# First inputs of three stages loaded, and weights split, in the stage before

## What was changed

Buffers for the first inputs of three stages are taken on the other side of the on-chip memory while the stage before runs, and are loaded there. For sparse attention these are the first query tiles, all keys, the index weights and constants; for the output product all weights, which are also split, and two input tiles; for the MLP the first input group and two weight blocks, the first of which is also split. The raw buffer of `w_o` shrinks from eight row blocks to four that are used in turn. Stages take their memory alternately from the left and the right side, and all stages' events are made at the start. The whole file lost one level of indentation, which is left out here.

```diff
+class Memory:
+    def sb(self, name, shape, dt=FP32):
+        return self.stack.enter_context(self.nc.sbuf_tensor(name, shape, dt, side=self.side))
...
 def prompt_forget_phase(nc, mem, ev, d, own, ahead):
...
             load(h, 0, SEQ, ev("kq_in", h % 2), ev("v_in", h % 2))
+            if h == 2:
+                ahead.load(sp)
...
+class SparseInputs:
+    def load(self, sp):
+        ev, d = self.ev, self.d
+        sp.dma_start(self.adm[:, :], d["consts"][:, C_ADM:C_ADM + P]).then_inc(ev("adm_in"), 16)
+        sp.dma_start(self.ident[:, :], d["consts"][:, C_ID:C_ID + P]).then_inc(ev("ident_in"), 16)
+        for a in range(2):
+            sp.dma_start(self.join[a * HD:(a + 1) * HD, :], d["consts"][0:HD, C_ID:C_ID + HD]).then_inc(ev("join_in"), 16)
+        sp.dma_start(self.selq[:, :], d["consts"][:, C_SELQ:C_SELQ + self.QG]).then_inc(ev("selq_in"), 16)
+        self.load_q(sp, "head", 0, 0)
+        self.load_q(sp, "index", 0, self.FIRST)
+        for q in range(4):
+            self.load_k(sp, q)
+        for h in range(HI):
+            src = d["iw_s"][0:SEQ, h:h + 1].rearrange("(n j a) h -> a j (n h)", j=self.QG, a=2)
+            for a in range(2):
+                dst = self.iw[h * self.QG:(h + 1) * self.QG, :, :, a].rearrange("p t i -> p (t i)")
+                sp.dma_start(dst, src[a], allow_slow_non_contiguous=True).then_inc(ev("iw_in"), 16)
...
 def prompt_sparse_phase(nc, mem, ev, d, own, ahead):
...
-        sp.dma_start(adm[:, :], d["consts"][:, C_ADM:C_ADM + P]).then_inc(ev("adm_in"), 16)
-        load_q("head", 0, 0)
-        load_k(0)
         rel = d["rel_t"]
         sp.dma_start(near[:, :, :], bass.AP(tensor=rel.tensor, ...)).then_inc(ev("near_in"), 16)
-        sp.dma_start(ident[:, :], d["consts"][:, C_ID:C_ID + P]).then_inc(ev("ident_in"), 16)
...
-        load_v(0)
         load_q("head", 1, 1)
-        load_q("index", 0, indexed[0])
-        for q in range(1, 4):
-            load_k(q)
+        for q in range(4):
             load_v(q)
...
 def sample_attend_phase(nc, mem, ev, d, own, ahead, sparse):
...
         load_small(0)
         for n in range(2, NKQ):
             load_k(n)
+        if sparse:
+            ahead.load_tiles(sp)
+            for k in range(ahead.RAW):
+                ahead.load_w(sp, k)
...
         for n in range(NQ4):
             load_v(n)
...
+            if sparse and n % 4 == 3 and ahead.RAW <= n // 4 + 1 < KD:
+                ahead.load_w(sp, n // 4 + 1)
...
                 if b + 2 < DB:
                     keys(b + 2, 0, G)
+                ahead.split_hi(act, b)
...
             finish(b)
+            if sparse:
+                ahead.split_lo(nc.vector, b)
...
+class OutInputs:
+    RAW = 4
+    def load_tiles(self, sp):
+        sp.dma_start(self.ident[:, :], self.d["consts"][:, C_ID:C_ID + P]).then_inc(self.ev("const_in"), 16)
+        for t in range(2):
+            sp.dma_start(self.mx[t][:, :], self.d["mixed"][t * P:(t + 1) * P, :]).then_inc(self.ev("m_in", t), 16)
+    def load_w(self, sp, k):
+        if k >= self.RAW:
+            sp.wait_ge(self.ev("w_split"), k - self.RAW + 1)
+        sp.dma_start(self.raw[k % self.RAW][:, :], self.d["w_o"][0, k * P:(k + 1) * P, :]).then_inc(self.ev("w_in", k % self.RAW), 16)
...
 def out_phase(nc, mem, ev, d, own, ahead):
...
-        sp.dma_start(ident[:, :], d["consts"][:, C_ID:C_ID + P]).then_inc(ev("const_in"), 16)
         load(0)
...
-        for k in range(KD):
-            sp.dma_start(w[:, k, :], d["w_o"][0, k * P:(k + 1) * P, :]).then_inc(ev("w_in", k), 16)
         load(1)
...
+            if t == 8:
+                for i in range(ahead.RAW0):
+                    ahead.load_w(sp, i)
+            if t == 9:
...
+                ahead.load_h(sp, 0, 3 * P)
...
-        for k in range(KD):
-            act.wait_ge(ev("w_in", k), 16)
-            act.copy(w_hi[:, k, :], w[:, k, :]).then_inc(ev("w_hi"), 1)
...
+            if t == 12:
+                ahead.split_hi(act)
...
-        for k in range(KD):
-            dve.wait_ge(ev("w_hi"), k + 1)
-            nc.vector.tensor_tensor(w_lo[:, k, :], w[:, k, :], w_hi[:, k, :].bitcast(FP32), ALU.subtract).then_inc(ev("w_split"), 1)
...
+            if t == 12:
+                ahead.split_lo(dve)
...
+class MlpInputs:
+    GT, RAW0 = 3 * P, 2
...
 def mlp_phase(nc, mem, ev, d, own, ahead):
...
+                if i < own.RAW0:
+                    continue
...
-                if n == 0 and b == 0:
-                    load_h(0)
...
-        weights_hi(0)
...
-        weights_lo(0)
```

More of the change, by code:

```diff
@@ new lines, in prompt_forget_phase, with sb, pb, chunks @@
+def prompt_forget_phase(nc, mem, ev, d, own, ahead):
+    def sb(name, shape, dt=FP32):
+        return mem.sb(name + "_fo", shape, dt)
+    def pb(name):
+        return mem.pb(name + "_fo")
+    two = range(2)
+    GT = 4
+    NG = NT // GT
+    KX = HD + 3
+    NQK, NTB, NPR, LAG, FLAG = 2, 3, 3, 2, 5
+    k1 = [sb(f"k1_{i}", [P, SEQ], F32R) for i in two]
+    k2 = [sb(f"k2_{i}", [P, SEQ], F32R) for i in two]
+    q1 = [sb(f"q1_{i}", [P, SEQ], F32R) for i in two]
+    q2 = [sb(f"q2_{i}", [P, SEQ], F32R) for i in two]
+    v = [sb(f"v_{i}", [P, NT, P], F32R) for i in two]
+    ident = sb("ident", [P, P])
+    caus = sb("caus", [P, P])
+    ident_r = sb("ident_r", [P, P], F32R)
+    caus_r = sb("caus_r", [P, P], F32R)
+    join = sb("join", [P, HD])
+    probs = [sb(f"probs{i}", [P, GT, SEQ]) for i in two]
+    p_hi = [sb(f"p_hi{i}", [P, BANK], F32R) for i in range(NPR)]
+    p_lo = [sb(f"p_lo{i}", [P, BANK], F32R) for i in range(NPR)]
+    outT = [sb(f"outT{i}", [P, BANK]) for i in two]
+    mixed = [sb(f"mix{i}", [P, GT, HD]) for i in two]
+    cmax = [sb(f"cmax{i}", [P, 4]) for i in range(4)]
+    nmax = [sb(f"nmax{i}", [P, 1]) for i in range(4)]
+    sums = [sb(f"sums{i}", [P, GT, 2]) for i in two]
+    rinv = [sb(f"rinv{i}", [P, 2 * GT]) for i in two]
+    ps_s = [pb(f"ps_s{i}") for i in range(NQK)]
+    ps_t = [pb(f"ps_t{i}") for i in range(NTB)]
+    ps_o = [pb(f"ps_o{i}") for i in two]
+    ps_f = pb("ps_f")
+    groups = [(h, g if h % 2 == 0 else NG - 1 - g) for h in range(HB) for g in range(NG)]
+    NX = len(groups)
+    def chunks(x):
+        g = groups[x][1]
+        return [(i, c) for i in range(GT) for c in range(g + 1)]
+    def width(x, i, c):
+        return BANK if c < groups[x][1] else (i + 1) * P
+    def blocks(x):
+        return GT * (groups[x][1] + 1)
+    def first(x, kb):
+        return max(0, kb - GT * groups[x][1])
+    def halves(x, i):
+        s = (GT * groups[x][1] + i + 1) * P
+        return [(0, s)] if s <= 1024 else [(0, 1024), (1024, s)]
+    a0, b0, e0 = [], [], []
+    na = nb = ne = 0
+    for x in range(NX):
@@ new lines, in prompt_forget_phase @@
+        na += len(chunks(x))
+        nb += blocks(x)
+        ne += sum(len(halves(x, i)) for i in range(GT))
+    a0.append(na)
+    b0.append(nb)
+    e0.append(ne)
+    ticks = []
+    for x in range(-1, NX):
+        nxt = chunks(x + 1) if x + 1 < NX else []
+        if x < 0:
+            for n, (i, c) in enumerate(nxt):
+                ticks.append(([(0, n, i, c)], None))
+            continue
+        n = 0
+        for kb in range(blocks(x)):
+            upto = min(len(nxt), -(-(kb + 1) * len(nxt) // max(1, blocks(x) - 2)))
+            ticks.append(([(x + 1, m, *nxt[m]) for m in range(n, upto)], (x, kb)))
+            n = upto
@@ new lines, in prompt_forget_phase, with last_block @@
+    ticks += [([], None)] * (FLAG + 3)
+    exps_at, pending = [], []
+    for k, (scores, b) in enumerate(ticks):
+        for x, n, i, c in scores:
+            if c == groups[x][1]:
+                pending += [(x, i, part) for part in range(len(halves(x, i)))]
+        following = ticks[k + 1][1] if k + 1 < len(ticks) else None
+        upto = len(pending) if b is None or (following and following[1] == 0) else 1
+        exps_at.append(pending[:upto])
+        pending = pending[upto:]
+    def last_block(k):
+        return 0 <= k < len(ticks) and ticks[k][1] is not None and ticks[k][1][1] == blocks(ticks[k][1][0]) - 1
@@ new lines, in _, with score, turn, weigh @@
+    @block.tensor
+    def _(pe):
+        def score(x, n, i, c):
+            h, g = groups[x]
+            u, s, w = a0[x] + n, h % 2, width(x, i, c)
+            keys_in(pe, h, g, c)
+            if u >= NQK:
+                pe.wait_ge(ev("logit_out"), u - NQK + 1)
+            t = GT * g + i
+            out = ps_s[u % NQK][:, 0:w]
+            rows, cols = slice(t * P, (t + 1) * P), slice(c * BANK, c * BANK + w)
+            pe.matmul(out, q1[s][:, rows], k1[s][:, cols], start=True, stop=False)
+            mm = pe.matmul(out, q2[s][0:KX, rows], k2[s][0:KX, cols], start=False, stop=c < g)
+            if c == g:
+                mm = pe.matmul(ps_s[u % NQK][:, w - P:w], ident_r[:, :], caus_r[:, :], start=False, stop=True)
+            mm.then_inc(ev("scored"), 1)
+        def turn(x, kb):
+            n = b0[x] + kb
+            pe.wait_ge(ev("probs_out"), e0[x + 1])
```

(305 more changed lines are left out.)

3872 lines of the change are left out of this document (1758 added, 2114 removed).

## The computation

```python
def mixer_sublayer(h, past, w_in, w_o, ...):
    proj = h @ w_in                                   # 1024 -> 2896
    a_q, a_k, a_v, i_q, i_k, i_w, b_q, b_k, b_v, f_z = split(proj)
    out_a = dsa_block(...)   # indexer scores, top 256 keys per query, softmax over those
    out_b = fox_block(...)   # causal attention with cumulated log forget gates
    return concatenate([out_a, out_b]) @ w_o, new_rows

def run_trunk(x, ...):
    x = x + mixer_sublayer(rmsnorm(x, g_attn), ...)
    h2 = rmsnorm(x, g_mlp)
    x = x + square(relu(h2 @ w_up)) @ w_down          # 1024 -> 4096 -> 1024
    return rmsnorm(x, g_final)
```

## Baseline

| | before |
|---|---|
| median of 3 runs | 4416.99 us (4412.74 to 4420.57) |
| the profiled execution's own time | 4417.96 us |
| its span in the trace | 4416.1 us |
| mean granted TensorE clock | 0.938 |
| TensorE matmul busy | 3862.1 us (87%) |
| VectorE busy | 2219.8 us (50%) |
| ScalarE busy | 1849.6 us (42%) |
| HBM over the span | 126 GB/s |

### Profiler output for the unedited kernel

The page is one execution under the profiler, slowest core; times in us unless marked ns, Lnnn a source line. Parts: engine busy times, 40 slices in busy tenths (PEclk is TensorE's granted clock), DMA queues, the critical chain, the costliest instruction groups (busy, mean ns, idle before and its releaser), DMA issues. The chain is left out here.

```text
span 4416.1 us, 58487 instructions
## 1 busy us (share of the span) xinstructions
PE 3862.1 (87%) x21510; PEld 3166.2 (72%) x21510; DVE 2219.8 (50%) x4664; ACT 1849.6 (42%) x3120; POOL 197.2 (4%) x267
## 2 busy tenths in 40 slices
PE   6999988989557888887586679699999999999998
PEld 6899977777534555544264458598998989989887
DVE  5322227777547776774187234253443525435254
ACT  4111116666446667675343232242332424334243
POOL 0000000000011110100100001100000000000000
PEclk9999999999879999998788889899999999999999
DMA  4345434323242211100696746644443444444454
GB/s 137 105 135 151 139 116 107 78 56 86 46 102 47 55 38 37 35 22 18 154 339 219 186 150 203 209 136 162 140 165 125 152 162 144 161 134 159 137 172 143
DMA packets 556547, 558.98 MB, mean 127 GB/s; under 512 B 225922, under 2 KB 457362, under 8 KB 551998
## 3 DMA queue, kind: packets, MB, share of 16 engines
q1 hardware_dynamic: 539666, 500.61, 38.1%
q0 software_dynamic: 16592, 54.55, 4.0%
HBM read 444.70 MB, written 110.36 MB: 126 GB/s over the span
## 5 line engine op out<-in xcount | busy, mean ns | idle before, releaser
L2457 DVE TENSOR_TENSOR w_lo<-w_raw,w_hi 128x2048 fp32r<-128x2048 f32 x192 | 440.2, 2292 | 643.3 <-ACT w_hi L2422 629.2
L2422 ACT CAST w_hi<-w_raw 128x2048 fp32r<-128x2048 f32 x192 | 365.9, 1906 | 568.8 <-PE ps_y L2407 541.6
L2386 PE MATMUL ps_u<-h_hi,w_hi 128*128 128x384 f32 (+1 forms) x1536 | 506.4, 330 | 48.9 <-DMA h_lo<-h2lo 27.2
L2387 PE MATMUL ps_u<-h_lo,w_hi 128*128 128x384 f32 (+1 forms) x1536 | 503.8, 328 | 0.0
L2388 PE MATMUL ps_u<-h_hi,w_lo 128*128 128x384 f32 (+1 forms) x1536 | 503.8, 328 | 0.0
L2405 PE MATMUL ps_y<-w_hi,hid_hi 128*128 128x512 f32 x1088 | 423.5, 389 | 0.5 <-DVE w_lo L2457 0.4
L2407 PE MATMUL ps_y<-w_hi,hid_lo 128*128 128x512 f32 x1088 | 423.4, 389 | 0.0
L2406 PE MATMUL ps_y<-w_lo,hid_hi 128*128 128x512 f32 x1088 | 423.3, 389 | 0.0
L340 PE MATMUL ps_u<-hT_hi,wi_hi 128*128 128x436 f32 (+1 forms) x920 | 337.6, 367 | 16.4 <-DVE hT_lo L469 13.3
L342 PE MATMUL ps_u<-hT_hi,wi_lo 128*128 128x436 f32 (+1 forms) x920 | 333.0, 362 | 0.0
L2386 PEld LDWEIGHTS ps_u<-h_hi,w_hi 128*128 128x128 f32 x1536 | 293.2, 191 | 54.8 <-DMA h_lo<-h2lo 27.6
(11 more groups left out here) (286 smaller groups left out, 7486.4 us busy)
## 6 DMA issues: line engine op xcount, KB each, us to landing
w_raw<-in_w_up SPq DMA_DIRECT2D x96, 1024.0 KB, 5.5
w_raw<-in_w_down SPq DMA_DIRECT2D x96, 1024.0 KB, 4.8
k_rows_b<-in_cache_b_k SPq DMA_DIRECT2D x32, 1024.0 KB, 11.5
v_rows_b<-in_cache_b_v SPq DMA_DIRECT2D x32, 1024.0 KB, 13.6
part_hi<-o_hi SPq DMA_DIRECT2D x68, 218.0 KB, 2.0
part_lo<-o_lo SPq DMA_DIRECT2D x68, 218.0 KB, 2.2
wi_raw<-in_w_in SPq DMA_DIRECT2D x18, 512.0 KB, 4.4
mx<-mixed SPq DMA_DIRECT2D x17, 512.0 KB, 6.4
```

The costliest lines, as they stand in the source:

```text
L2386: pe.matmul(out, w_hi[s][:, c], h_hi[:, k, 0:w], start=(k == 0), stop=False)
L2387: pe.matmul(out, w_hi[s][:, c], h_lo[:, k, 0:w], start=False, stop=False)
L2422: act.copy(w_hi[i % 2][:, :], raw[i % RAW][:, :]).then_inc(ev("w_hi"), 1)
L2457: nc.vector.tensor_tensor(w_lo[i % 2][:, :], raw[i % RAW][:, :], w_hi[i % 2][:, :].bitcast(FP32), ALU.subtract)\
```

## Expected

Stages run one after another, so TensorE's idle time at three stage borders lies on the path to the end. Removing 10 + 20 + 14 + 16 = 60 us and adding 15 gives net 45 us, 4372 us, range 4350 to 4400 us.

## Measured

New time over old: 0.9884, so faster.

| | before | after |
|---|---|---|
| median | 4417.34 us (4 runs, 4412.74 to 4420.57) | 4364.62 us (4 runs, 4356.52 to 4373.07) |
| ratio, 95% interval | | 0.9884, 0.9870 to 0.9899 |
| the profiled execution's own time | 4417.96 us | 4356.52 us |
| its span | 4416.1 us | 4354.7 us |
| mean granted TensorE clock | 0.938 | 0.949 |

What follows compares the result with a forecast made beforehand.

Steps and rivals of the forecast that it cites:

- 60 us removed and 15 added: Whole kernel: idle time removed at three stage borders, 10 + 20 + 14 + 16, against costs in stages carrying early loads; net 45 us.
- 10 for the first score: Head of sparse attention: first score came 16 us after first load; with one table landing of about 6 us left, 10 go.
- 20 of the 29 us in which TensorE then stood idle: Sparse attention's first 44 us: queued inputs will lie ready, but the next tiles' dependent steps remain, so 20 us go.
- 14 us forecast at the border: Start of output product: 20.9 us from first issue to first product; two transposed tiles and splits, about 6 us, remain.
- 11 us given back in the stage that carries the loads: Sample attention: 3 MB ahead of its first values, 16 us of transfer counted half, 8 us; eight weight splits 3 us.
- 16 us forecast at the border: Start of MLP: 16.7 us from first issue to first matmul; input, weights and split all ready, so 16 us go.
- 4 us given back: Output stage: 4 MB cross the tile loads once and one split delays a tile, adding 4 us.
- The way to slower: Early loads cost full transfers, about 33, 22 and 15 us; sparse attention's idle 20 us stay: 4447 us; slower's chance 0.04.

## Looking back

### Why the prediction was right, and where it was not

The main cause of the measured 52.7 us is the head of the sparse attention. With its first inputs alone loaded ahead the kernel took 4382.4 us against 4416.9 us, 34.5 us less; by the traces the stage shrank by 39.7 us (867.5 us against 907.2 us, means of three and two traces). The prediction had the mechanism right: TensorE stands still at three borders of stages, the loads ahead take that away, and the stages that carry the loads pay a part back. Its forecast, 60 us removed and 15 added, so 4372 us, came out 7 us above the measured 4364.6 us. That it came so close is partly luck: three of its terms were mis-sized, and they partly cancelled.

**Sparse attention, 30 us forecast (10 for the first score, 20 of the 29 us in which TensorE then stood idle).** The mechanism held, the second size was too small. The first softmax step moved from 16.8 to 8.5 us behind the stage's first issue, 8.3 us for the 10. The other part, some 31 us, was not limited to 20 by the dependent steps of the next tiles, as the prediction put it. In the old order 61 small loads, up to the end of the first index query, were issued one behind another by SyncE in 43.4 us, 0.7 us each. The first index scores waited 27.3 us, the second index tile another 11.0 us, which lay past the 44 us that the prediction looked at. That second tile started 70.5 us behind the first issue before and 30.4 us after: its 40 us, and not the 36 us of the scores of the first index tile (45.3 to 8.9 us), are what the stage gained. The stores of the stage bear this out, the second and the last of 32, before:

```profile
1260.76 0.55 POOL L1084 DMA_DIRECT2D mixed<-mix_sp  x1 [22.44 <-DVE mix_sp L1431]
...
2080.42 0.54 POOL L1084 DMA_DIRECT2D mixed<-mix_sp  x1 [13.75 <-DVE mix_sp L1431]
```

and after:

```profile
1217.95 0.55 POOL L1112 DMA_DIRECT2D mixed<-mix_sp  x1 [18.55 <-DVE mix_sp L1459]
...
2037.82 0.54 POOL L1112 DMA_DIRECT2D mixed<-mix_sp  x1 [13.75 <-DVE mix_sp L1459]
```

Counted from the first issue (1180.45 and 1177.74), the second store comes 40.1 us earlier and the last 39.9 us: the whole lead is won by the second. In the trace with the sparse attention's loads alone it is 39.8 us at the second store and 36.1 us at the last, so a few us can be lost again behind it, but none are won.

The rival, that the queue's order and not the earlier start is what counts, was tried without loading anything ahead. With the first index query issued by ScalarE its scores came 25 us earlier, but the kernel gained only 9.1 us, because the values and the second query, still in the old queue, became the next wait. With 18 key loads moved as well it gained 13.8 us, which the runs don't tell from the 9.1, and the index weights left in SyncE's queue took 25.8 us to issue and not 14.1 us. So the order of issue explains a part, and neither of the two orders tried gave the whole; sorting SyncE's own loads by first use was not tried.

The Trainium skill says in "DMA: Bandwidth & Descriptors", section "Issuing engines are not separate DMA queues", that issuing from several engines saves only the sequencer's time to issue, and that this is usually small beside the transfer. The second agrees with the trace load by load: one issue took about 0.7 us, where the loads of the index queries took 2.4 us in the median from issue to landing. But at the head of this stage the issues add up, 61 of them to 43.4 us, and TensorE stood idle for 27.3 us in a row behind them. The first agrees in so far as the loads moved to ScalarE brought the first index scores 25 us forward; that nothing else is saved no run here shows.

**Output product, 14 us forecast at the border, 11 us given back in the stage that carries the loads.** The border gave 14.6 us. The sample attention grew by 6.3 us in the mean of its traces (170.3 us with the weights, 164.0 us without), so half of the transfer's 16 us plus 3 us for the splits was too much. Alone, this part made the kernel 7.9 us faster.

**MLP, 16 us forecast at the border, 4 us given back.** The border gave 16.7 us. The 4 us were the step that failed: the output stage took 245.5 us with the MLP's loads and 229.7 us without them, 15.8 us more. The prediction counted 4 MB that cross the tile loads once, and one tile delayed by a split. The trace has 5 MB that cross them twice: two input tiles stand in the queue right behind 2 MB and 3 MB, and TensorE waits 5.9 and 6.0 us for them. Of the 4 us that remain, 3.7 us are what the transposes and first products behind each wait took longer, at a granted clock of 0.50 (1.2 GHz), where a tile that did not wait had 1.00 (2.4 GHz). By the traces this part nets 1 us; the kernel without it took 4371.5 us, ratio 0.9899 (0.9878 to 0.9921), which the runs don't tell from the whole change, 0.9884 (0.9870 to 0.9899).

**The sum.** By the traces the parts are 39.7 + 14.6 - 6.3 + 16.7 - 15.8 = 48.9 us. By the runs the sparse attention and the output product gave 34.5 and 7.9 us alone, 42.4 us together, and 45.1 us when both were loaded ahead without the MLP. The whole change gave 52.7 us, by its interval 45 to 57 us. What lies between these figures is not assigned to any part; two traces of the same instructions differ by up to 5 us in one stage.

**The way to slower** needed each early load to cost its whole transfer. It did cost about that in the output stage (15.8 us for the 15), but not in the sample attention (6.3 us for the 22); and the forgetting attention, which carries the loads of the sparse one, took no longer: 482.9 us from its first to its last store, against 488.2 us before.

### What to carry to other kernels

Before counting what an early load hides, read the next wait behind the one it removes: here the tile that set the gain was the second, not the first. A load ahead costs most where it stands in the same queue right before a transfer that the running stage needs within one tile: here 2 MB and 3 MB ahead of two tile loads cost 15.8 us, nearly all of the 16.7 us that they saved. Put it behind the last such transfer, or in small pieces between them (neither was tried here), and read the price from the stage that carries it. Where a stage begins with dozens of small loads, their issue is a cost of its own, which shows as idle time that no transfer's size explains.

### What the runs showed of the hardware that was not expected

A second issuing queue is not free for the first: the same 16 loads of single columns took SyncE 14.1, 16.9 and 25.8 us to issue with 0, 16 and 34 other loads given to ScalarE. And two waits of 6 us, in a stretch where TensorE otherwise never stands still (38.9 of 39.0 us busy without them), made the stage 15.8 us longer and not 12: TensorE came out of each idle time at a granted clock of 0.50 (1.2 GHz) and did 13 matmuls in 3.6 us where 22 are done at 1.00 (2.4 GHz).
